# A mixture-of-experts encoder: the 64 slots of an expert block in rank order instead of a permuted order

## The chip, the cores and the metric

One core of a Trainium2 chip runs the whole program. The metric is the device time of one execution in microseconds (us), median of several runs. The kernel before takes 1612.18 us (three runs, 1612.14 to 1612.2).

## What is computed

An encoder trunk of two layers over 512 tokens of width 1024, in float32. Each layer has a mixer (layer 0: grouped attention and a convolution module, layer 1: differential attention) and then a hierarchical mixture of experts; the change touches only the latter. Its reference, cut to the core:

```python
g_val, g_idx = lax.top_k(softmax(xt @ w_group + b_group), 1)        # one of 4 groups
e_val, e_idx = lax.top_k(softmax(el_g), 2)                          # two of its 8 experts
gate = g_val[:, None] * e_val / sum(e_val)
...
def expert_block(args):
    xblk, e = args
    return (silu(xblk @ w1[e]) * (xblk @ w3[e])) @ w2[e]
...
y = zeros((N, D)).at[buf_tok].add(yb * buf_w[:, None])
```

Each of the 512 tokens goes to two experts, so a layer has 1024 pairs of token and expert over 32 experts. Routing the inputs that `setup_inputs()` gives through the reference gives these counts of tokens for experts 0 to 31:

- layer 0: 30 25 27 31 18 33 41 39 32 23 45 45 25 36 30 28 32 35 26 35 40 38 30 30 23 32 27 30 33 41 33 31
- layer 1: 24 7 36 24 30 26 1 12 29 0 105 151 3 30 28 62 1 1 4 6 3 1 16 6 179 16 2 44 119 17 28 13

## The kernel before, in words

**Blocks and slots.** The pairs of one expert are cut into blocks of SLOT = 64. An expert has one block up to 64 tokens, one more for each further 64, so layer 0 has 32 blocks and layer 1 has 38. Within a block a token has a rank (how many earlier tokens went to the same expert, modulo 64). The router on DVE (`router`, L1339) turns the rank into a slot: `slotsel` (L1422) is a one-hot matrix, 1 where the constant of slot s equals the token's rank. The constant is `slotrank` (L1619), `s % 4 * 16 + s // 4`: slot s holds rank 16 * (s % 4) + s // 4, so that rank r sits in slot 4 * (r % 16) + r // 16. PE multiplies this selection with token numbers (L767, L773), which yields two tables of row numbers, one column for each block: `idxI` for the gathers, `rowI` for the scatters. A slot without a token gets a row number beyond the bounds check, and its row isn't moved.

**A gather** (POOL, L1563) brings the rows of one block from `hn_dram` in HBM into `xg2`, 128 partitions of 512 floats: partition s holds the first half of slot s's row, partition 64 + s the second half (2048 bytes each). **A scatter** (L1575) writes the 128 half rows of `ysb` to `y_dram` in the same arrangement.

**One block on PE** (`experts`, L776): up-projections of the 64 rows with w1 and w3 (L813), while ACT (L1064) and DVE (L1468) make the gated hidden values; then transposes of these (L794, L795) and of the next block's gathered rows (L788), then the down-projection with w2 (L829). ACT copies the result (L1071), POOL scatters it.

**The order of the weights.** SP loads an expert's w1 and w3 (2048 KB each, `load_w13`, L428) and w2 (2048 KB, `load_w2`, L441) into a ring of RING = 3 experts. `refill` (L499) waits until the last block of expert e - 3 has done its up-projections, issues w1 and w3 of expert e, waits for its down-projections, and issues w2:

```python
sp.wait_ge(s_g1[l], done * 2)
...
sp.wait_ge(s_g2[l], done)
load_w2(l, s, e)
```

POOL issues gather b + 2 when the rows of block b + 1 have been copied to `xT`, then scatter b. Gathers and scatters go over DMA queue q0, weights over q1. All queues share the core's 16 DMA engines.

Of the kernel before, what the change touches and what calls it, by code (L numbers as in the profile page):

```python
# [11 lines left out]
P = 128  # L12
T, D = 512, 1024
TT, KD = T // P, D // P
# [10 lines left out]
SLOT = 64  # L25
# [8 lines left out]
C_COLS = {}  # L34
_at = 0
for _n, _w in (("ident", P), ("blk64", P), ("mean128", P), ("tri", P), ("ones", P), ("triexp", NE + 1),
               ("thr", 7), ("iota", SLOT), ("slotrank", SLOT), ("dia32", 32), ("tokg", 2 * TT), ("tokv", 2 * TT), ("half", 1), ("gath", 1), ("eps6", 1), ("eps5", 1),
               ("ropec", TT * HD), ("ropes", TT * HD)):
    C_COLS[_n] = (_at, _w)
    _at += _w  # L40
# [12 lines left out]
def build(nc, x, consts, params, bucket, norm_final, ev_w_in, ev_w_out, od_w_in, od_w_out, w1, w3, w2, out):  # L53
# [6 lines left out]
    ALU, ACT, AX = mybir.AluOpType, mybir.ActivationFunctionType, mybir.AxisListType.X  # L60

    ctx = ExitStack()
    with ctx:
# [38 lines left out]
        def cst(name):  # L102
            a, w = C_COLS[name]
            return CT[:, a:a + w]
# [72 lines left out]
        slotsel = tl.take("slotsel", [P, 8, SLOT])  # L177
# [39 lines left out]
        rk = keep2.take("rk", [P, 6, 8])  # L217
# [181 lines left out]
        def bcast(ap, n):  # L399

            return ap.unsqueeze(2).broadcast_to([ap.shape[0], ap.shape[1], n])
# [687 lines left out]
        def _(dve):  # L1089
# [249 lines left out]
            def router(l):  # L1339
# [8 lines left out]
                def link(ins):  # L1348

                    step[0] += 1  # L1350
                    ins.then_inc(s_v, 1)
                    dve.wait_ge(s_v, step[0])
# [21 lines left out]
                it = cst("iota")  # L1374
# [24 lines left out]
                for j in range(2):  # L1399
# [19 lines left out]
                link(dve.tensor_tensor(rk[:, 3, :], rk[:, 2, :], rk[:, 1, :], ALU.add))  # L1419
                link(dve.scalar_tensor_tensor(out=rk[:, 4, :], in0=rk[:, 1, :], scalar=-float(SLOT), in1=rk[:, 0, :],  # L1420
                                              op0=ALU.mult, op1=ALU.add))
                dve.tensor_tensor(slotsel[:, :, :], cst("slotrank").unsqueeze(1).broadcast_to([P, 8, SLOT]), bcast(rk[:, 4, :], SLOT), ALU.is_equal)  # L1422
                link(dve.tensor_tensor(blksel[:, :, :], it[:, 0:NBLK + 1].unsqueeze(1).broadcast_to([P, 8, NBLK + 1]), bcast(rk[:, 3, :], NBLK + 1), ALU.is_equal))
                dve.tensor_tensor(blkt[:, :, :], blksel[:, :, :], bcast(cst("tokg"), NBLK + 1), ALU.mult).then_inc(s_sel, 1)
                dve.wait_ge(s_idx, l + 1)
# [64 lines left out]
            for l in range(DEPTH):  # L1490
                (mixer0, mixer1)[l]()
                router(l)
                experts(l)
                combine(l)
# [106 lines left out]
def shape_constants():  # L1601
    import numpy as np

    c = np.zeros((P, C_W), np.float32)

    def put(name, value):
        a, w = C_COLS[name]
        c[:, a:a + w] = value

    p = np.arange(P)  # L1610
    put("ident", np.eye(P))
    put("blk64", (p[:, None] // 64 == p[None, :] // 64) / 64.0)
    put("mean128", 1.0 / P)
    put("tri", p[:, None] < p[None, :])
    put("ones", 1.0)
    put("triexp", p[:, None] < np.arange(NE + 1)[None, :])
    put("thr", SLOT * (1.0 + np.arange(7)))
    put("iota", np.arange(SLOT))
    put("slotrank", np.arange(SLOT) % 4 * (SLOT // 4) + np.arange(SLOT) // 4)  # L1619
    put("dia32", p[:, None] % 32 == np.arange(32)[None, :])  # L1620
    tok = p[:, None] + P * np.repeat(np.arange(TT), 2)[None, :]
    put("tokg", 2 * tok - 2 * T)
    put("tokv", 2 * tok + np.tile(np.arange(2), TT)[None, :] - 2 * T)
    put("gath", (2 * T + p // SLOT)[:, None])
    put("half", (4 * T + p // SLOT)[:, None])
    put("eps6", 1e-6)
    put("eps5", 1e-5)
    tok = np.arange(T)
    inv = 10000.0 ** (-np.arange(16) / 16.0)
    ang = np.concatenate([np.tile((tok // 64)[:, None] * inv, 2), np.tile((tok % 64)[:, None] * inv, 2)], axis=1)  # L1630
    sign = np.tile(np.repeat([-1.0, 1.0], 16), 2)
    put("ropec", np.cos(ang).reshape(TT, P, HD).transpose(1, 0, 2).reshape(P, -1))
    put("ropes", (np.sin(ang) * sign).reshape(TT, P, HD).transpose(1, 0, 2).reshape(P, -1))

    rel = np.arange(REL) - (T - 1)
    n = np.abs(rel)
    f = np.float32
    large = 8 + (np.log(np.maximum(n, 1).astype(f) / f(8)) / f(math.log(128 / 8)) * f(8)).astype(np.int32)
    bucket = np.where(rel > 0, 16, 0) + np.where(n < 8, n, np.minimum(large, 15))
    onehot = (np.arange(32)[:, None] == bucket[None, :]).astype(np.float32)  # L1640
    return c, np.ascontiguousarray(onehot[:, ::-1])
# [47 lines left out]
```

## Time and profile of the kernel before

| what | value |
|---|---|
| median of 3 runs | 1612.18 us |
| time of the profiled execution | 1614.38 us |
| its span, first to last instruction | 1612.5 us |
| expert phase of layer 0, first up-projection to last down-projection | 285 to 753 us |
| expert phase of layer 1 | 1100 to 1587 us |
| PE busy | 1401.8 us (87%) |
| bytes moved by DMA | 471.53 MB |

The profiled execution is 1.9 us longer than its span (what lies around it) and 2.2 us longer than the median of the unprofiled runs. The page cuts the span into 40 slices of 40.3 us: a digit is a busy share in tenths, and the GB/s row is what the 16 DMA engines moved together. The chain that ended last goes back from the last instruction to what released each step.

### The profile page before, as it was taken

Reading aid. Unit: us, or ns where it says so; the run is one execution under the profiler, and the core shown is the slowest. Engines: PE = TensorE matmul, PEld = TensorE weight load, DVE = VectorE, ACT = ScalarE, POOL = GpSimd, SP = SyncE. Lnnn points to the kernel's source line nnn. Section 1 sums busy time; section 2 is a strip of 40 time slices with the busy share of each in tenths; the row PEclk is TensorE's granted clock in tenths of the full one; section 3 lists DMA queues with packets and bytes.
Section 4 is the critical chain, followed back from the end, with each engine's and each line's share of the span. In section 5 each row is a group of like instructions: output and inputs, shape, how many; then the busy total and the mean of one; then the engine's idle time right before and its main releaser. Section 6 shows DMA issues by size and latency. Waiting matters only on the chain.

```text
span 1612.5 us, 26473 instructions
## 1 busy us (share of the span) xinstructions
PE 1401.8 (87%) x10102; PEld 868.5 (54%) x10103; DVE 448.8 (28%) x1031; ACT 502.6 (31%) x967; POOL 222.8 (14%) x344
## 2 busy tenths in 40 slices
PE   6998995998888879885799989968998999789993
PEld 5874684554444434443688645764554555445551
DVE  4344735111101010112433499351111111111114
ACT  4415743122122121222322378341222222212222
POOL 4020000121111111111000000101111122112211
PEclk9999997999999998998899999987999999999997
DMA  4313046699999999999233210676999899999995
GB/s 167 106 67 131 2 183 260 281 423 423 427 422 425 425 422 428 423 424 346 101 104 103 66 35 23 251 270 234 423 425 421 362 419 422 420 425 423 423 386 174
DMA packets 69173, 471.53 MB, mean 292 GB/s; under 512 B 10892, under 2 KB 12044, under 8 KB 35840
## 3 DMA queue, kind: packets, MB, share of 16 engines
q1 hardware_dynamic: 54720, 442.96, 67.3%
q0 software_dynamic: 11520, 17.35, 2.9%
q10 hardware_dynamic: 2880, 10.49, 1.7%
q8 instruction: 37, 0.61, 0.2%
q14 instruction: 16, 0.13, 0.0%
HBM read 465.98 MB, written 25.20 MB: 305 GB/s over the span
## 4 chain that ended last, share of the span: by engine, by line
PE 60%; DMA 28%; DVE 5%; ACT 2%; issue 2%; SPq 0%; POOL 0%; DVEq 0%; ACTq 0%; POOLq 0%
DMA w<-in_w 25%; PE bank L813 21%; PE bank L385 18%; PE bank L829 8%; PE bank L601 2%; DMA xg<-hn_dram,icol 1%; PE bank L685 1%; PE bank L697 1%; DVE hh L1468 1%; PE bank L661 1%; PE bank L650 1%; ACT sgate L1064 1%; DMA YG<-y_dram 1%; PE bank L545 1%; PE bank L794 1%
## 5 line engine op out<-in xcount | busy, mean ns | idle before, releaser
L813 PE MATMUL bank<-w,xT 128*64 128x256 f32 x4480 | 529.7, 397 | 77.7 <-DMA w<-in_w 75.5
L813 PEld LDWEIGHTS bank<-w,xT 128*64 128x64 f32 x4480 | 337.4, 144 | 292.3 <-issue 151.6
L1468 DVE TENSOR_TENSOR hh<-bank,sgate 64x256 f32<-64x256 f32 x140 | 59.6, 426 | 836.0 <-ACT sgate L1064 836.0
L829 PE MATMUL bank<-w,hT 128*64 128x512 f32 x1120 | 255.8, 598 | 0.4 <-ACT hT L1067 0.4
L1064 ACT ACTIVATE sgate<-bank 64x256 f32<-64x256 f32 x140 | 52.5, 375 | 464.4 <-PE bank L813 464.4
L829 PEld LDWEIGHTS bank<-w,hT 128*64 128x64 f32 x1120 | 74.3, 136 | 124.9 <-issue 120.3
L344 ACT ACTIVATE whi<-raw 128x512 fp32r<-128x512 f32 (+1 forms) x112 | 67.8, 615 | 165.7 <-PE bank L385 149.7
L1071 ACT ACTIVATE ysb<-bank 128x512 f32<-128x512 f32 x70 | 41.8, 597 | 238.3 <-PE bank L829 238.3
L352 DVE TENSOR_TENSOR wlo<-raw,whi 128x512 fp32r<-128x512 f32 (+1 forms) x112 | 77.5, 702 | 138.3 <-ACT whi L344 138.2
L1575 POOL DMA_INDIRECT y_dram<-ysb,rcol x70 | 71.6, 1023 | 189.4 <-ACT ysb L1071 189.4
L385 PE MATMUL bank<-whi,hi 128*128 128x512 f32 x224 | 90.6, 404 | 3.5 <-DVE wlo L352 3.5
L1064 ACT ACT_TABLE_LOAD x70 | 89.8, 1283 | 1.2
L1560 POOL COPY icol<-idxI 128x1 uint32 (+1 forms) x72 | 13.2, 183 | 551.4 <-DVE xT L1460 551.2
L385 PE MATMUL bank<-whi,lo 128*128 128x512 f32 x224 | 88.3, 394 | 0.0
L385 PE MATMUL bank<-wlo,hi 128*128 128x512 f32 x224 | 88.2, 394 | 0.0
L385 PE MATMUL bank<-hi,whi 128*128 128x512 f32 x208 | 81.7, 393 | 2.9 <-DVE lo L1117 2.9
L1563 POOL DMA_INDIRECT xg<-hn_dram,icol x72 | 75.2, 1044 | 56.2 <-POOL icol L1560 40.2
L385 PE MATMUL bank<-lo,whi 128*128 128x512 f32 x208 | 81.4, 391 | 0.0
L385 PE MATMUL bank<-hi,wlo 128*128 128x512 f32 x208 | 81.4, 391 | 0.0
L794 PE MATMUL bank<-CT,hh 128*128 128x128 f32 x140 | 45.9, 328 | 12.6 <-DVE hh L1468 12.2
L1067 ACT ACTIVATE hT<-bank 128x128 f32<-128x128 f32 x140 | 38.8, 277 | 57.5 <-PE bank L795 52.1
L1013 ACT ACTIVATE Pm<-Pm,nmx 128x512 f32<-128x512 f32 x64 | 45.7, 714 | 31.5 <-DVE nmx L1323 31.5
(225 smaller groups left out, 1378.2 us busy)
## 6 DMA issues: line engine op xcount, KB each, us to landing
w<-in_w SPq DMA_DIRECT2D x188, 2048.0 KB, 31.7
raw<-in_od_w_in SPq DMA_DIRECT2D x12, 1024.0 KB, 5.2
w<-in_w SPq DMA_DIRECT2D x8, 1024.0 KB, 23.7
raw<-in_ev_w_in SPq DMA_DIRECT2D x6, 1024.0 KB, 5.3
raw<-in_ev_w_out SPq DMA_DIRECT2D x4, 1024.0 KB, 8.3
hn_dram<-HN ACTq DMA_DIRECT2D x8, 512.0 KB, 3.2
YG<-y_dram SPq DMA_DIRECT2D x8, 512.0 KB, 6.1
YG<-y_dram ACTq DMA_DIRECT2D x8, 512.0 KB, 6.4
```

The lines of the kernel that those rows point to most:

```text
L344: act.activation(chunked(whi[:, u % 4, 0:w], G, False), chunked(raw[:, c % 2, k % 4, 0:w], G, True), ACT.Copy).then_inc(s_uhi, 1)
L352: dve.tensor_tensor(chunked(wlo[:, u % 4, 0:w], G, False), chunked(raw[:, c % 2, k % 4, 0:w], G, True), chunked(whi[:, u % 4, 0:w].bitcast ...
L385: last = pe.matmul(b, lhsT, rhs, start=(k == 0 and n == 0), stop=(k == KD - 1 and n == 2))
L794: pe.transpose(bank[:, 0:P], hh2[:, 2 * c * P:2 * c * P + P], ident)
L813: last = pe.matmul(B[(1, 4)[c]][j * SLOT:j * SLOT + SLOT, 0:HH], xT[:, k, :], W13[s][:, j, k, c * HH:c * HH + HH], start=k == 0, stop=k == ...
L829: last = pe.matmul(B[3][j * SLOT:j * SLOT + SLOT, :], hT[:, k, :], W2[s][:, k, j * 512:j * 512 + 512], start=k == 0, stop=k == FK - 1)
L1013: act.activation(Pm[:, n % 2, m, :], Pm[:, n % 2, m, :], ACT.Exp, bias=nmx[:, 2 * n % 64 + m:2 * n % 64 + m + 1], accum_out=ssum[:, 2 * n ...
L1064: act.activation(sgate[SLOT:P, c * HH:c * HH + HH], B[(1, 4)[c]][0:SLOT, 0:HH], ACT.Silu).then_inc(s_sg[l], 1)
L1071: act.activation(ysb[:, :], B[3][:, :], ACT.Copy).then_inc(s_yev[l], 1)
L1468: dve.tensor_tensor(hh[:, c * HH:c * HH + HH].rearrange("q (a p) -> q a p", a=2), B[(1, 4)[c]][SLOT:P, 0:HH].rearrange("q (p a) -> q a p", ...
L1563: pool.indirect_dma_start(out=xg2[:, :], out_offset=None, in_=hn_dram[l].rearrange("t (h c) -> (t h) c", h=2), in_offset=bass.IndirectOffs ...
L1575: pool.indirect_dma_start(out=y_dram[l], out_offset=bass.IndirectOffsetOnAxis(ap=rcol[:, :], axis=0), in_=ysb[:, :], in_offset=None, bound ...
```

## The change

The constant `slotrank` goes away and `slotsel` compares with `iota` (0, 1, 2, ..., 63): slot s holds the token of rank s. A block of n tokens so fills slots 0 to n - 1, where before it filled the first slot of every group of four, then the second, and so on. Everything else stays: the gathers still fetch half rows into all 128 partitions (slot s in partitions s and 64 + s), the scatters read the same partitions, and each engine's instructions and their order are the same, apart from the line numbers, which go down by one after L37. The table of constants has 64 columns fewer, so its load (L420) moves 1180 columns instead of 1244, and what lies behind it in SBUF begins 256 bytes earlier in each partition.

```diff
@@ -34,7 +34,7 @@
 for _n, _w in (("ident", P), ("blk64", P), ("mean128", P), ("tri", P), ("ones", P), ("triexp", NE + 1),
-               ("thr", 7), ("iota", SLOT), ("slotrank", SLOT), ("dia32", 32), ("tokg", 2 * TT), ("tokv", 2 * TT), ("half", 1), ("gath", 1), ("eps6", 1), ("eps5", 1),
+               ("thr", 7), ("iota", SLOT), ("dia32", 32), ("tokg", 2 * TT), ("tokv", 2 * TT), ("half", 1), ("gath", 1), ("eps6", 1), ("eps5", 1),
                ("ropec", TT * HD), ("ropes", TT * HD)):
@@ -1419,7 +1419,7 @@
-                dve.tensor_tensor(slotsel[:, :, :], cst("slotrank").unsqueeze(1).broadcast_to([P, 8, SLOT]), bcast(rk[:, 4, :], SLOT), ALU.is_equal)
+                dve.tensor_tensor(slotsel[:, :, :], it.unsqueeze(1).broadcast_to([P, 8, SLOT]), bcast(rk[:, 4, :], SLOT), ALU.is_equal)
@@ -1616,7 +1616,6 @@
     put("iota", np.arange(SLOT))
-    put("slotrank", np.arange(SLOT) % 4 * (SLOT // 4) + np.arange(SLOT) // 4)
     put("dia32", p[:, None] % 32 == np.arange(32)[None, :])
```

## Rows read from the trace of the kernel before

**Rows 1.** Page, parts 1 and 2: engines' busy shares, 40 slices of the span.
```profile
PE 1401.8 (87%) x10102; PEld 868.5 (54%) x10103; DVE 448.8 (28%) x1031; ACT 502.6 (31%) x967; POOL 222.8 (14%) x344
...
PEclk9999997999999998998899999987999999999997
DMA  4313046699999999999233210676999899999995
GB/s 167 106 67 131 2 183 260 281 423 423 427 422 425 425 422 428 423 424 346 101 104 103 66 35 23 251 270 234 423 425 421 362 419 422 420 425 423 423 386 174
```

**Rows 2.** Page, part 5: groups (line, engine, op, count, busy, mean ns, idle).
```profile
L1468 DVE TENSOR_TENSOR hh<-bank,sgate 64x256 f32<-64x256 f32 x140 | 59.6, 426 | 836.0 <-ACT sgate L1064 836.0
...
L1575 POOL DMA_INDIRECT y_dram<-ysb,rcol x70 | 71.6, 1023 | 189.4 <-ACT ysb L1071 189.4
...
L1563 POOL DMA_INDIRECT xg<-hn_dram,icol x72 | 75.2, 1044 | 56.2 <-POOL icol L1560 40.2
```

**Rows 3.** Waits, whole span: who waited for whom, us, times, longest.
```profile
PE bank L813 <- DMA w<-in_w: 75.5, 32, 3.7
```

**Rows 4.** Stretches of 20 us, first layer: engines' busy time, PEclk, DMA share, GB/s.
```profile
335.00:355.00 20.00, 19.83 (x170) 11.60 (x166) 2.12 (x5) 5.92 (x11) 3.47 (x5) 1.00 1.00 419
355.00:375.00 20.00, 19.67 (x151) 10.48 (x149) 2.51 (x5) 5.55 (x11) 4.90 (x8) 1.00 1.02 425
...
535.00:555.00 20.00, 16.50 (x108) 8.30 (x109) 1.91 (x4) 3.46 (x7) 3.87 (x7) 0.91 1.01 424
...
715.00:735.00 20.00, 16.20 (x134) 9.37 (x130) 1.97 (x4) 3.56 (x7) 2.44 (x4) 1.00 1.01 422
```

**Rows 5.** Chain that ended last, first layer: start us, us, what.
```profile
366.97 35.28 DMA w<-in_w
402.38 8.69 PE bank L813 x64
...
411.66 37.06 DMA w<-in_w
448.84 7.15 PE bank L813 x64
...
635.18 10.04 PE bank L813 x64
...
688.80 39.22 DMA w<-in_w
728.14 7.15 PE bank L813 x64
...
740.32 6.98 PE bank L813 x64
```

**Rows 6.** L813 on PE in 375 to 745 us: what ended its idle time.
```profile
  DMA w<-in_w: 54.1, 23
```

**Rows 7.** Stretches of 20 us, second layer.
```profile
1115.00:1135.00 20.00, 18.88 (x158) 10.97 (x155) 2.40 (x5) 5.72 (x10) 3.49 (x5) 1.00 1.01 422
...
1275.00:1295.00 20.00, 19.67 (x152) 10.41 (x150) 2.66 (x5) 5.97 (x11) 4.37 (x8) 1.00 0.73 290
...
1395.00:1415.00 20.00, 16.92 (x126) 9.52 (x124) 1.68 (x4) 3.56 (x7) 2.44 (x4) 0.91 1.02 425
...
1455.00:1475.00 20.00, 19.66 (x167) 11.65 (x163) 2.67 (x6) 4.44 (x10) 3.17 (x5) 1.00 1.02 425
```

**Rows 8.** Chain that ended last, second layer.
```profile
1187.32 6.93 PE bank L813 x64
...
1194.86 38.00 DMA w<-in_w
1232.98 7.15 PE bank L813 x64
...
1281.04 6.93 PE bank L813 x64
...
1364.76 6.93 PE bank L813 x64
...
1372.28 36.67 DMA w<-in_w
1409.08 8.81 PE bank L813 x64
...
1418.48 36.12 DMA w<-in_w
1454.73 7.15 PE bank L813 x64
```

**Rows 9.** L813 on PE in 1375 to 1455 us: what ended its idle time.
```profile
  DMA w<-in_w: 13.8, 6
```

**Rows 10.** Page, part 3: DMA queues (packets, MB, share of 16 engines).
```profile
q1 hardware_dynamic: 54720, 442.96, 67.3%
q0 software_dynamic: 11520, 17.35, 2.9%
```

**Rows 11.** Page, part 6: DMA issues (count, KB each, median us to landing).
```profile
w<-in_w SPq DMA_DIRECT2D x188, 2048.0 KB, 31.7
```

**Rows 12.** Tile xg (the gathers): who waited for it, issue to landing.
```profile
  PE bank L783: 12.2, 2
  DVE xT L1460: 10.6, 4
  PE bank L794: 0.4, 1
...
DMA to landing us min/median/max: 2.1/7.0/10.1
```

## The prediction

> **What bounds the kernel now.** I read the page first. In the 40 slices [rows 1] PE is busy 87% of the span, and in two long stretches, the expert phases of the two layers, the DMA digit is 9 and the engines move 418 to 431 GB/s. Both could be the bound there, so an average doesn't decide. The waits name a candidate: PE's up-projections waited 32 times for a weight transfer, 75.5 us together [rows 3]. Stretches show where. In layer 0 PE is nearly full up to 375 us (19.8 of 20 us), because three experts were loaded ahead; after that PE is busy about 16.4 of 20 us at a DMA share of 1.0 [rows 4], and 54.1 us of the waits lie there, 23 of them [rows 6]. The share of 1.0 says that the 16 DMA engines have work without a gap: this stretch runs at the pace of the transfers, not at PE's.
>
> The chain of waits says the same [rows 5]: a weight transfer of 35 to 39 us, one up-projection, the next transfer, and so on. A transfer of 2048 KB takes 4.9 us at 425 GB/s, yet lands 31.7 us after its issue [rows 11]: it stands in the queue behind those of the two experts before it. The turns go three experts at a time, from 402.38 to 728.14 us in seven turns: 325.76 / 21 = **15.51 us per expert**.
>
> Layer 1 has 38 blocks instead of 32, and is bound by both in turn: PE is full and the DMA share falls to 0.73 at 1275 to 1295 us, while at 1395 to 1415 us PE has 16.9 of 20 us [rows 7]. The chain enters the transfers three times, before the up-projections at 1232.98, 1409.08 and 1454.73 us; between 1232.98 and 1371.8 and after 1454.73 it is PE alone [rows 8].
>
> **The change part by part.** No instruction is added, removed or moved on any engine: one comparison on DVE (L1422) reads another constant. The load of the constants is 32 KB smaller; at 425 GB/s that is 0.08 us, once, before the first mixer: nothing. What changes is in which partitions the rows of a gather and a scatter lie, and so which of the 16 DMA engines moves them.
>
> *Price of a row.* An engine moves 425 / 16 = 26.6 GB/s [rows 4], so a half row of 2048 bytes costs it **0.077 us**. The share of queue q0 gives a bound from above: 2.9% of 1612.5 us is 46.8 us per engine for 17.35 MB / 16 = 1.084 MB, or 0.088 us for 2048 bytes, with the packets that carry next to nothing in it [rows 10]. I take 0.077. The count of q0's packets is 11520 for 72 gathers, 70 scatters [rows 2] and two stores of zeros, 80 for each, whatever its number of tokens; that doesn't change.
>
> *Which engine moves which rows.* No row names the engine. Every DMA here covers 128 partitions, so I take 8 for each of 16 engines; each half of the block (partitions 0 to 63 and 64 to 127) then has 8 engines. Three arrangements are possible in principle: groups of four partitions dealt in turn (an engine has slots 4e to 4e+3 and 32+4e to 35+4e), eight neighbours, or every 16th partition. The period tests them. Weights alone: 3 x 2.097 MB / 425 GB/s = 14.80 us per expert. To it comes what the most loaded engine has of gathers and scatters. From the token counts of layer 0, by the permuted order, the worst engine has 142 half rows in 32 blocks by the groups of four (the sum of n / 8 rounded up), 151 by the eight neighbours, 256 by every 16th partition. Twice that (gather and scatter) by 0.077 us, over 32 experts, gives 15.48, 15.53 and 16.03 us. Measured is 15.51: the third is out, the first two cannot be told apart by it. I take the groups of four. The packet records of the trace, which no view prints one by one, bear on it: in the second gather of layer 0 four packets were half filled, and each ran on an engine of its own, where eight neighbours would put them on two. My chance rests on that.
> The Trainium skill (DMA: Bandwidth & Descriptors, The descriptor swizzle) gives the same groups of four: partitions 0 to 3 and 32 to 35 on the first engine. No row here prints it.
>
> *Layer 0.* In the permuted order the worst engine's rows are n / 8 rounded up; in rank order the engine of slots 0 to 3 and 32 to 35 has 4 of every block and up to 4 more when n is over 32. For the many experts of 24 to 32 tokens that is 4 and 4: no change. For 18 or 23 it is 4 for 3, for 39 or 40 tokens 8 for 5. Summed over the 32 counts: 142 before, **169** after (the lightest engine: 114 before, 80 after). That is 27 rows, in gather and scatter 54; two of the scatters come after the last transfer on which the chain waits (728.14 us). So 52 x 0.077 = **4.0 us**. All of it lies on the path, since the queue never empties between 295 and 735 us [rows 4], a weight counts as landed only when its slowest engine is through, and the PE waits end at that landing. The engines that have fewer rows now run ahead, but nobody waits for them.
>
> *Layer 1.* The sum is 142 before and 180 after, 38 rows more; here only those count that lie before a landing on the chain [rows 8]. The gathers and scatters before the landing at 1232.9 us have 6 + 10 = 16 rows more on the worst engine (experts 0 to 3 and 7): 1.2 us. Then PE is the chain, and the transfers catch up: the share of 0.73 at 1275 us [rows 7] says that the queue ran empty, which clears what had piled up. From the up-projections' end at 1288 us it fills again. Before the landing at 1409.0 us lie 17 more rows (1.3 us), between that and the one at 1454.6 us some 9 (0.7 us). Experts of four to seven tokens are the cause there: 4 rows on that engine for 1. What comes after 1454.73 us is covered by PE, which waits no more. Sum **3.2 us**. The six waits there are 13.8 us in all [rows 9], so this is not at the edge of vanishing.
>
> *The gathers themselves.* A gather lands 7.0 us after its issue (2.1 to 10.1), and PE waited for one only 0.4 us beyond each layer's first [rows 12]. An engine still has the same number of packets per gather; four fuller ones cost at most 4 x 0.077 = 0.3 us more, in blocks of over 32 tokens. Cover: the gather is wanted 9.2 us after its issue in a PE-bound block. If that is gone, some ten blocks times 0.3 = 3 us. I take 0 and keep 3 for the range.
>
> *Clock.* The granted clock is 1.00 in full stretches and 0.91 and less where PE waits (2.4 GHz, for a part of them 1.2) [rows 4, 7]. An up-projection then takes up to 10.04 instead of 6.93 us [rows 5], which the queue of weights hides, except in the last two blocks of layer 0 (728.14 and 740.32, both at full clock now). If a slower piece falls there, 3 us more; for a luckier one nothing, since it is at full clock. I take 0.
>
> **The sum.** 4.0 + 3.2 = **7.2 us more**. The profiled execution (span 1612.5, its own time 1614.38 us) would be 1621.6, and the median, 2.2 us lower, **1619.4 us**, 0.45% over 1612.18. I count 0.2%, 3.2 us, as what a measurement can tell from no change.
>
> **The rivals.**
>
> *No change* (0.15). The transfers share one limit, so that only the bytes count, and these are the same; or an engine that isn't the one of slots 0 to 3 is the slowest already, for another reason, by several us per layer. Time 1612. Against the first: each stretch gives 418 to 431 GB/s whether PE is full or waits, and the period fits the worst engine (15.48), but the mean engine's 128 rows would give 15.42, only 0.09 us from the measured 15.51; so this test is weak.
> The Trainium skill (same page, Where 436 GB/s comes from) says that for transfers from HBM the HBM side binds, at about 358 GB/s; the trace has 425 [rows 4], so that limit isn't met here, and by it the change would cost nothing.
>
> *Faster* (0.04). The engines that lose rows are now the slowest. The engine of slots 28 to 31 and 60 to 63 goes from 114 to 80 rows. It sets the pace now if it is slower on weights by more than (142 - 114) x 0.154 = 4.3 us per layer. Time is won only from 8.5 us on, since the engine of slots 0 to 3 gains 4.2 us of delay; from 13.7 us on the whole 34 x 0.154 = 5.2 us is won in layer 0 and, in proportion, 4 in layer 1: 1603 us. Against it: the period would be 14.80 + 0.55 (its 114 rows) + 8.5 / 32 = 15.62 us at the least, and 15.78 for the full gain, not 15.51.
> The Trainium skill (same page, Latency and other measured facts) calls DMA engines 7 and 15 usually slower than the others, and by its swizzle those have these slots; no row here shows it.
> The arrangement by every 16th partition would also be faster (256 rows to 154), by 15.7 us in layer 0 alone, but the period speaks against it.
>
> *Much slower* (0.05). Eight neighbours per engine: rank order fills 4 of 8 engines with 8 rows each and leaves the others empty, 151 to 256 rows in layer 0: 105 x 0.154 = 16.2 us, and 155 to 243 rows in layer 1, about half of 13.6 us on the path: some 23 us, 1635.
>
> **How the numbers follow.** The forecast (0.76) has its own range: from 3.5 us (another engine is slower by about 1.5 us a layer already and is overtaken) to 10 us (all 65 rows on the path, 65 x 0.154), or 12 with late gathers or a slow last block. The range from 1614.5 to 1623.5 leaves out the faster cases (0.04), most of *no change* (0.12 of it) and the neighbours and the tail above (0.05), about 2 in 10. Faster 0.04; same 0.16 (*no change*, and a sliver of the forecast); slower 0.80.
>
> **What would show it.** Right: the period in layer 0's chain becomes 15.65 us (37 of the 52 rows come after the first of the seven turns: 15.51 + 37 x 0.077 / 21); layer 0's last down-projection ends 4 us later, while the phase's beginning stays; the waits L813 <- w grow from 75.5 to about 82 us; layer 1 grows by some 3 us at its three landings and not after the last; q0's packets stay 11520, the GB/s at share 1.0 the same. Wrong: a period of 15.5 or less, a DMA share under 1.0 in layer 0 with PE waiting, gathers that land after 9 us in the median, or a gain or loss outside the expert phases.

## The result and the profile after

The changed kernel takes **1620.14 us** (median of 7 runs, 1616.42 to 1621.92), the one before 1612.18 (7 runs, 1610.35 to 1616.11): a ratio of 1.0039, with a 95% interval of 1.0023 to 1.0055. The medians are 8.0 us apart, the ratio stands for 6.3 (3.7 to 8.9); 7.2 and 1619.4 us were forecast.

The page of the changed kernel, parts 1 to 3, beside [rows 1, 10]:

```profile
span 1618.2 us, 26473 instructions
...
PE 1402.9 (87%) x10102; PEld 867.4 (54%) x10103; DVE 449.1 (28%) x1031; ACT 502.5 (31%) x967; POOL 223.8 (14%) x344
...
PEclk9999996999989999998899999988999999999997
DMA  4313046799999999997333210666999899999985
GB/s 165 105 67 131 1 182 263 298 423 424 426 423 423 425 425 424 423 423 298 112 104 104 64 35 23 269 251 252 421 424 423 355 422 424 422 422 410 422 371 173
...
q0 software_dynamic: 11520, 17.35, 2.9%
```

The span is 5.7 us longer and PE's busy time nearly the same (1402.9 for 1401.8 us): what was added is waiting. Queue q0 has the same packets and bytes, and the rate in the full slices of layer 0 is 423 to 426 GB/s (422 to 428 before). So it is not more traffic. The waits, beside [rows 3]:

```profile
PE bank L813 <- DMA w<-in_w: 83.3, 34, 4.1
```

7.8 us more, about the 6.5 that I had named. Stretches of layer 0, with the same boundaries as [rows 4]:

```profile
335.00:355.00 20.00, 19.66 (x164) 11.44 (x162) 3.09 (x6) 5.83 (x12) 3.49 (x6) 1.00 1.00 418
...
535.00:555.00 20.00, 16.03 (x113) 7.89 (x110) 2.42 (x5) 3.54 (x8) 3.87 (x7) 1.00 1.00 422
...
715.00:735.00 20.00, 16.06 (x112) 8.81 (x110) 1.54 (x3) 3.18 (x6) 2.44 (x4) 0.85 1.01 422
```

PE is full at 335 us as before, and later waits at a DMA share of 1.0 to 1.01: the stretch is bound as before, by the transfers. The chain of layer 0, beside [rows 5]:

```profile
365.77 36.63 DMA w<-in_w
402.53 7.15 PE bank L813 x64
...
690.60 39.49 DMA w<-in_w
730.22 9.88 PE bank L813 x64
...
745.12 6.93 PE bank L813 x64
```

From 402.53 to 730.22 us it again makes seven turns of three experts: 327.69 / 21 = 15.60 us per expert, where it was 15.51: 0.09 us more, of 0.14 forecast (15.65). The chain of layer 1, beside [rows 8]:

```profile
1160.85 28.50 DMA w<-in_w
1189.47 7.15 PE bank L813 x64
...
1197.21 38.24 DMA w<-in_w
1235.58 7.15 PE bank L813 x64
...
1374.89 37.10 DMA w<-in_w
1412.12 7.15 PE bank L813 x64
...
1419.86 38.86 DMA w<-in_w
1458.85 8.83 PE bank L813 x64
...
1472.71 6.93 PE bank L813 x64
...
1580.35 6.93 PE bank L813 x64
```

It enters the transfers at 1235.58, 1412.12 and 1458.85 us, as before, and once more at 1189.47. Behind 1458.85 us it is PE alone, but the first up-projection there takes 8.83 us, where it took 7.15 [rows 8].

### The profile page after: what moved, and what is told of

It reads as the page before. It is cut to its first block, busy times and chain, and to the rows that moved or that the text cites. A ratio compares the mean times of both kernels' runs of the same rounds, so it can differ in the third digit from the quotient of the medians.

```text
span 1618.2 us, 26473 instructions
## 1 busy us (share of the span) xinstructions
PE 1402.9 (87%) x10102; PEld 867.4 (54%) x10103; DVE 449.1 (28%) x1031; ACT 502.5 (31%) x967; POOL 223.8 (14%) x344
## 4 chain that ended last, share of the span: by engine, by line
PE 58%; DMA 31%; DVE 5%; ACT 2%; issue 2%; SPq 0%; POOL 0%; ACTq 0%; DVEq 0%; POOLq 0%
DMA w<-in_w 27%; PE bank L813 20%; PE bank L385 18%; PE bank L829 7%; PE bank L601 2%; DMA xg<-hn_dram,icol 1%; PE bank L685 1%; PE bank L697 1%; PE bank L661 1%; PE bank L650 1%; DMA YG<-y_dram 1%; DVE hh L1468 1%; PE bank L545 1%; ACT sgate L1064 1%; PE bank L727 1%
## 5 line engine op out<-in xcount | busy, mean ns | idle before, releaser
L813 PE MATMUL bank<-w,xT 128*64 128x256 f32 x4480 | 531.8, 398 | 85.4 <-DMA w<-in_w 83.3
L813 PEld LDWEIGHTS bank<-w,xT 128*64 128x64 f32 x4480 | 338.3, 144 | 301.7 <-issue 161.2
```

The lines of the kernel that those rows point to most:

```text
L813: last = pe.matmul(B[(1, 4)[c]][j * SLOT:j * SLOT + SLOT, 0:HH], xT[:, k, :], W13[s][:, j, k, c * HH:c * HH + HH], start=k == 0, stop=k == ...
```

## The experiments

Each is measured beside the kernel before on the same chip. "Period" is the time per expert in layer 0's chain, over six or seven turns of three experts. The chains don't all enter and leave at the same experts, so I also read the stretch from the start of expert 9 to that of expert 30 from every run's timeline of PE: 15.51 us per expert before, 15.60 to 15.62 in the changed kernel (three profiles of each), and 15.64, 15.64, 16.03, 15.47, 15.52, 15.45, 15.16 and 15.24 in experiments 1 to 8. The periods below agree with these within 0.02 us.

### 1. The order alone, with the same table of constants

```diff
-    put("slotrank", np.arange(SLOT) % 4 * (SLOT // 4) + np.arange(SLOT) // 4)
+    put("slotrank", np.arange(SLOT))
```

> The order of the slots alone: the constant slotrank stays, with 0, 1, 2 ... in it, so the table of constants and all addresses are those of before. If the order is the whole change (my theory): the time of the changed kernel, 1620 us (1617 to 1622), 1.003 to 1.006 of before. If the smaller table or the addresses 256 bytes earlier had a part in it: nearer to 1612.

Measured: 1622.18 us (6 runs), ratio 1.0055 (1.0038 to 1.0071); the time is 0.2 us above what was expected, the ratio within it. Its chain:

```profile
372.67 7.15 PE bank L813 x64
...
701.31 7.15 PE bank L813 x64
```

328.64 / 21 = 15.65 us per expert. So the order of the slots is the change; neither the smaller table nor the addresses make the loss.

### 2. The reversed order

```diff
+    put("slotrank", SLOT - 1 - np.arange(SLOT))
```

> Slot s holds rank 63 - s, so the engines change roles: the one of slots 60 to 63 and 28 to 31 gets the 169 and 180 half rows, the one of slots 0 to 3 the 80 and 79. If all 16 engines are alike and the most loaded one sets the pace: as the changed kernel, 1620 us (1617 to 1623). If the engines of slots 28 to 31 and 60 to 63 are slower than others by themselves: more than that, by what they are slower (over 1624). If the engine of slots 0 to 3 is slow by itself and that made the loss: near 1612.

Measured: 1621.62 us (6 runs), ratio 1.0057 (1.004 to 1.0073). Its chain:

```profile
416.46 7.15 PE bank L813 x64
...
698.23 8.47 PE bank L813 x64
```

Six turns: 281.77 / 18 = 15.65 us, as in experiment 1; from expert 9 to expert 30 the two take 328.4 and 328.5 us. It makes no difference which engines get the many rows. The rival in which the engines of slots 28 to 31 and 60 to 63 are slow by themselves falls at the size that it needed (4.3 us per layer), and so does its mirror image.

### 3. An order that separates groups of four from eight neighbours

```diff
+    group = np.array([0, 8, 2, 10, 4, 12, 6, 14, 1, 9, 3, 11, 5, 13, 7, 15])
+    put("slotrank", 4 * np.argsort(group)[np.arange(SLOT) // 4] + np.arange(SLOT) % 4)
```

> An order that tells the two arrangements of partitions over engines apart. Ranks 0 to 3 in slots 0 to 3, 4 to 7 in slots 32 to 35, 8 to 11 in slots 8 to 11, 12 to 15 in slots 40 to 43, and so on. Engines with groups of four (4e to 4e+3 and 32+4e to 35+4e): the worst has 8 half rows of nearly every block, 256 and 243 instead of 142: +16 us in layer 0 (114 x 0.154 = 17.6 at most), +9 in layer 1, 1637 us (1632 to 1642), period in layer 0 near 16.0 us. Engines with eight neighbouring partitions: the worst has 169 and 180 instead of 151 and 155: +3 and +2, 1617 us, period 15.6. If the transfers share one limit and only bytes count: 1612.

Measured: 1642.18 us (5 runs), ratio 1.0175 (1.0154 to 1.0196), 28 us more than before by the ratio and at the upper end of what was expected. The gathers and scatters move the same bytes in the same packets (first fence, page part 3), yet the period is 336.70 / 21 = 16.03 us (second fence, chain):

```profile
q0 software_dynamic: 11520, 17.35, 2.9%
```

```profile
408.38 9.72 PE bank L813 x64
...
704.00 40.96 DMA w<-in_w
745.08 8.64 PE bank L813 x64
```

The arrangement in groups of four had asked for 16.0, eight neighbours for 15.6. Together with the changed kernel, which lost 8 us and not 23, this settles which rows share a limit. (That the limit is the DMA engine itself, and not something on its way to the memories that the same rows share, no run separates; "engine" stands for either.) Nor is it how full the packets are: in the packet records of the traces, which no view prints one by one, this order and the changed kernel have the same 4160 packets of two half rows and 128 of one, where the kernel before has 3508 and 1432. Stretches of 100 us of the same run show what the imbalance does:

```profile
395.00:495.00 100.00, 83.15 (x590) 45.02 (x586) 9.69 (x19) 19.51 (x37) 14.74 (x24) 0.91 1.01 425
...
595.00:695.00 100.00, 80.00 (x558) 42.82 (x554) 9.26 (x18) 19.13 (x36) 14.96 (x26) 0.91 0.99 411
```

In the last one the mean share of the engines falls to 0.99 and the rate to 411 GB/s, although PE is busy only 80 of 100 us. I read it so: the lightly loaded engines have run so far ahead that they stand idle at times, while the transfers still wait for the loaded ones. No view shows the engines one by one, but the same bytes at a lower rate speak against one limit common to all transfers.

### 4. Turned by the expert's number: the load balanced

The permuted order of before, turned by the number of the expert. In `router`:

```diff
+                count(dve.tensor_tensor(rk[:, 5, :].rearrange("p (t j) -> p t j", j=2), rk[:, 0, :].rearrange("p (t j) -> p t j", j=2), lohi[:, :, :], ALU.add))
...
-                link(dve.scalar_tensor_tensor(out=rk[:, 4, :], in0=rk[:, 1, :], scalar=-float(SLOT), in1=rk[:, 0, :],
+                link(dve.scalar_tensor_tensor(out=rk[:, 4, :], in0=rk[:, 1, :], scalar=-float(SLOT), in1=rk[:, 5, :],
                                               op0=ALU.mult, op1=ALU.add))
+                link(dve.tensor_scalar(rk[:, 0, :], rk[:, 4, :], float(SLOT), -float(SLOT), ALU.is_ge, ALU.mult))
+                link(dve.tensor_tensor(rk[:, 4, :], rk[:, 4, :], rk[:, 0, :], ALU.add))
```

> The permuted order of before, turned by the expert's number: rank r of expert e sits where rank (r + e) mod 64 sat, for three more small DVE operations in each router (two of them on the path, 0.2 us each). The worst engine then has 131 and 129 half rows instead of 142 and 142. If the worst engine's load sets the pace: -1.5 us in layer 0, -1.1 in layer 1, +0.8 for the operations: 1610.5 us (1609 to 1613), period 15.48 or less. If engine loads don't matter: 1613.

Measured: 1614.69 us (12 runs) beside 1613.13 for before in the same comparison (17 runs); ratio 1.0003 (0.9991 to 1.0016). Its chain:

```profile
401.96 7.15 PE bank L813 x64
...
726.90 10.03 PE bank L813 x64
```

The period is 324.94 / 21 = 15.47 us, as expected (15.48), but the time is not below before: a gain of 2 us less 0.8 us for the operations is not to be seen in runs that scatter by some us each way. As an improvement it is a miss.

### 5. and 6. The turned orders of the changed and of the paired kernel

These test whether the *sum* of an engine's rows counts or the fullest engine of *each* block. Both take the code of experiment 4 with another multiple of the expert's number and the subtraction of 64 repeated:

```diff
+                count(dve.scalar_tensor_tensor(out=rk[:, 5, :].rearrange("p (t j) -> p t j", j=2), in0=lohi[:, :, :], scalar=4.0,
+                                               in1=rk[:, 0, :].rearrange("p (t j) -> p t j", j=2), op0=ALU.mult, op1=ALU.add))
...
+                for _ in range(2):
```

(scalar 8.0 and range(4) in the paired one, with the constant of experiment 3.)

> Rank order turned by four slots per expert: rank r of expert e in slot (r + 4e) mod 64, for five more small DVE operations in each router (four on the path, 0.8 us per layer). Every single block still has 4 or 8 half rows on its worst engine, as the changed kernel, but the worst engine is another one from expert to expert: 145 and 138 in all instead of 169 and 180. If the load that an engine sums up over the experts sets the pace: as before, 1612 + 1.6, 1614 us (1611 to 1616), layer 0's period 15.5. If the most loaded engine of each block does (every transfer waits for its own worst engine): as the changed kernel, 1620 + 1.6, period 15.6 or more.

> The same for the paired order, turned by eight ranks per expert (nine more small DVE operations per router, 1.6 us per layer): every block has 8 half rows on its worst engine, the sum over the experts is 143 and 144 instead of 256 and 243. If the summed load sets the pace: the 28 us of the paired order are gone but for 3 us of DVE and 1 to 3 in layer 1: 1616 us (1613 to 1620), layer 0's period 15.5 instead of 16.03. If the worst engine of each block does: 1640 and more.

Measured: 1616.09 us and 1616.07 us (12 runs each) beside 1613.56 for before; ratios 1.0009 (0.9995 to 1.0022) and 1.0011 (0.9998 to 1.0024). The chains, first of rank order turned, then of the paired order turned:

```profile
418.35 7.15 PE bank L813 x64
...
697.78 7.15 PE bank L813 x64
```

```profile
373.66 7.15 PE bank L813 x64
...
698.08 7.15 PE bank L813 x64
```

279.43 / 18 = 15.52 and 324.42 / 21 = 15.45 us per expert. In the paired order every block still gives its worst engine 8 half rows, and of the 28 us all but 2 are gone, since from one expert to the next it is another engine. So a transfer doesn't wait for the imbalance of its own moment: what counts is the load that one engine sums up while the queue of weights is never empty. The sum doesn't give the last hundredths: with 143 half rows on the worst engine, against 142 in the kernel before, the period is 0.06 us shorter, and why is open.

### 7. and 8. The price of a row

The kernel before, with all row numbers of the gathers (first) or of the scatters (second) beyond the bounds. The gathers' version leaves out the fetching of the tokens' rows, so the experts work on other data; the scatters' leaves out the storing of the results, and adds rows of `hn_dram` in their place.

```diff
-    put("gath", (2 * T + p // SLOT)[:, None])
+    put("gath", (4 * T + p // SLOT)[:, None])
```

```diff
-    put("half", (4 * T + p // SLOT)[:, None])
+    put("half", (8 * T + p // SLOT)[:, None])
...
-                sp.dma_start(YG[:, 2 * t, :], y_dram[l][4 * t * P:4 * (t + 1) * P, :].rearrange("(p j h) n -> p j (h n)", j=2, h=2)[:, 0, :]
+                sp.dma_start(YG[:, 2 * t, :], hn_dram[l][t * P:t * P + P, :]
```

(and the same in the load by ACT, L1074.)

> Kernel before, but every gather's row numbers lie beyond the bounds check, so the gathers move no rows and the experts compute with what stands in xg2; packets, waits and order stay. Price of a gathered row on the worst engine: with 0.077 us the period in layer 0 falls by 142 x 0.077 / 32 = 0.34 us, from 15.51 to 15.17; layer 0 -10 us, layer 1 -4 to -7, 1597 us (1593 to 1600). If rows are moved beside the weights for nothing: period 15.5 and 1612.

> Kernel before, but every scatter's row numbers lie beyond the bounds check, so the scatters move no rows, and the combination at the layer's end reads hn_dram in the place of y_dram. Price of a scattered row: if it equals a gathered one, period 15.17 and 1597 us (1593 to 1600), as without gathered rows. If writes to HBM are dearer than reads: less. If a scattered row costs the weights nothing: period 15.5.

Measured: 1602.94 us (ratio 0.992, 0.9893 to 0.9947) and 1594.97 us (0.9879, 0.9849 to 0.991), 4 runs each. Queue q0 and the chain, first without gathered rows, then without scattered ones:

```profile
q0 software_dynamic: 11680, 8.98, 1.7%
...
400.39 7.15 PE bank L813 x64
...
718.74 8.83 PE bank L813 x64
```

```profile
q0 software_dynamic: 11520, 8.98, 1.8%
...
401.52 7.15 PE bank L813 x64
...
721.51 7.15 PE bank L813 x64
```

The periods are 318.35 / 21 = 15.16 and 319.99 / 21 = 15.24 us; 15.17 was expected of both. Of the times, for which 1593 to 1600 us was expected, the first is a miss. The worst engine is relieved of 142 / 32 = 4.44 half rows per expert, so a gathered one costs 0.35 / 4.44 = 0.079 us, a scattered one 0.27 / 4.44 = 0.061, and the mean of the two is 0.070. In experiment 3 it has 16 instead of 8.9 per expert, and 0.52 us more: 0.073. Each of the two prices rests on one profile, but their periods are 0.08 us apart, and those of three profiles of one kernel 0.01. The packets themselves don't show the difference: one of two half rows takes 159 ns in the median where only scatters move rows, 160 ns where only gathers do. Where it arises is open. The whole times are no measure here: since layer 0 computes other values, layer 1 routes its tokens differently (71 blocks instead of 70 in all in the first).

### 9. to 12. Two more profiles of each kernel

> The kernel before, for a second profile. If the full clock after the last wait for a weight (728.14 and 1454.73 us in the first profile, 7.15 us each) was luck: one of the two up-projections slower here, 8.8 to 10 us. If it belongs to this kernel: both 7.15 again. From the first up-projection of layer 0 to that of expert 30: 443.0 us within 0.7; in layer 1 to expert 24's 354.7 within 1.

> The kernel before, a third profile: the same is expected as of its second, 443.0 us to expert 30 in layer 0 and 354.7 us to expert 24 in layer 1.

> The changed kernel, for a second profile. By the load of the worst engine 446 to 447 us to expert 30 in layer 0, and 356.7 to 358 to expert 24 in layer 1. If the slower clock behind the last wait is luck: not slow in one of the layers; if it belongs to the longer waits: slow in both again (9.9 and 8.8 us in the first profile).

> The changed kernel, a third profile: the same is expected as of its second, 446 to 447 us to expert 30 in layer 0 and 356.7 to 358 us to expert 24 in layer 1.

Times of the stretches in three profiles of each kernel (us, in the order in which they were taken, from the starts and ends of L813's groups in the timeline of PE):

| stretch | before | changed | difference of the means |
|---|---|---|---|
| start of the span to layer 0's first up-projection | 285.11, 286.89, 285.71 | 284.01, 283.54, 285.42 | -1.6 |
| layer 0, expert 0 to the start of expert 30 | 443.03, 442.84, 443.32 | 446.21, 446.74, 446.07 | +3.3 |
| from there to the end of the last up-projection | 19.13, 19.37, 22.05 | 21.81, 22.02, 21.81 | +1.7 |
| from there to layer 1's first up-projection | 352.75, 351.00, 349.41 | 350.10, 349.52, 349.73 | -1.3 |
| layer 1, expert 0 to the start of expert 24 | 354.71, 355.82, 355.64 | 356.72, 357.59, 357.37 | +1.8 |
| from there to the end of the last up-projection | 126.73, 126.73, 126.73 | 128.41, 128.41, 128.41 | +1.7 |
| from there to the end of the span | 31.07, 31.16, 31.42 | 30.95, 29.98, 30.23 | -0.8 |

The sum is +4.8 us (the spans are 1613.5 and 1618.3 us in the mean), and +7.2 without the first and the last row. The first row lies ahead of all that the order of slots touches, and in the profiles of all kernels here it varies from 283.5 to 287.5 us; its -1.6 I take for luck. The -0.8 of the last row is not explained.

The stretch up to the landings of layer 0 repeats in each kernel within 0.7 us, so what differs there is the kernels, not luck. Its seven turns repeat better still: 325.76, 325.77 and 325.71 us before, 327.69, 327.90 and 327.95 in the changed kernel.

The one of layer 1 is a mixture. From the start of expert 19 to that of expert 24, where PE waits for every landing, it takes 75.8 us in all three profiles of before and 77.4 in all three of the changed kernel (77.2 and 77.4 in experiments 1 and 2, 75.7 to 76.3 in the balanced orders of experiments 4 to 6): +1.6 us, and firm. Up to the start of expert 10 the means are 0.8 us apart, but single profiles of one kernel differ by up to 1.4. Between the two, the up-projection of expert 10 ran at the lower clock in two of three profiles of before and in one of three of the changed kernel, which moves all that follows by 1.6 to 1.8 us. For this reason the whole stretch doesn't put the other runs in the order of their load: 355.0 us in experiment 2, 357.8 in experiment 5.

The stretch behind expert 24's start is firm too. The timeline of PE shows what it is; each line has the start and the duration of an up-projection and the wait before it. First the second profile of before (experts 30 of layer 0 and 22, 23 and 24 of layer 1), then the first profile of the changed kernel (experts 30 and 24), then its third (experts 22, 23 and 24):

```profile
729.73 7.13 PE L813 MATMUL bank<-w,xT 128*64 128x256 f32 x64 [1.68 <-DMA w<-in_w]
...
1425.29 7.13 PE L813 MATMUL bank<-w,xT 128*64 128x256 f32 x64 [1.18 <-DMA w<-in_w]
...
1440.52 8.81 PE L813 MATMUL bank<-w,xT 128*64 128x256 f32 x64 [3.05 <-DMA w<-in_w]
...
1455.92 7.13 PE L813 MATMUL bank<-w,xT 128*64 128x256 f32 x64 [1.54 <-DMA w<-in_w]
```

```profile
730.22 9.86 PE L813 MATMUL bank<-w,xT 128*64 128x256 f32 x64 [3.77 <-DMA w<-in_w]
...
1458.85 8.81 PE L813 MATMUL bank<-w,xT 128*64 128x256 f32 x64 [3.95 <-DMA w<-in_w]
```

```profile
1429.36 8.81 PE L813 MATMUL bank<-w,xT 128*64 128x256 f32 x64 [3.54 <-DMA w<-in_w]
...
1444.30 7.13 PE L813 MATMUL bank<-w,xT 128*64 128x256 f32 x64 [1.08 <-DMA w<-in_w]
...
1460.40 8.81 PE L813 MATMUL bank<-w,xT 128*64 128x256 f32 x64 [3.93 <-DMA w<-in_w]
```

PE waited 1.54 us for expert 24 of layer 1 in the kernel before, which then ran at full clock for its 7.13 us. In the changed kernel PE waited 3.95 us, and expert 24 took 8.81. The stretch of 20 us around it, of the changed kernel, shows that this is the clock:

```profile
1455.00:1475.00 20.00, 15.99 (x116) 9.21 (x118) 1.54 (x3) 5.06 (x8) 3.24 (x5) 0.91 1.01 423
```

The granted clock is 0.91 of 2.4 GHz, so 1.2 GHz for a part of it, where it was 1.00 [rows 7]. All three profiles of each kernel agree: 7.13 us after 1.53 to 1.54 us of waiting, 8.81 after 3.91 to 3.95.

The transfers alone don't make the wait 2.4 us longer. In this stretch PE takes turns: a slow up-projection (8.81 us) leaves a short wait behind it, a fast one (7.13) a long one. In the kernel before the slow ones are experts 21 and 23, in the changed kernel 20, 22 and 24; the two part at expert 20, which PE awaited for 2.8 to 2.9 us before and then ran at full clock, and for 3.2 us in the changed kernel and then ran slow. Of the 2.4 us, 1.7 are there because expert 23 was fast; the transfers were later by the other 0.7. I read it so that the later landings moved the slow turn onto the last landing, where it is on the path; shown is the sequence, which all three profiles of each kernel have, and experiments 1 and 2 as the changed kernel. It doesn't take the load of rank order: of the balanced orders, experiments 4 and 5 lose 1.5 us in the last stretch as well, and experiment 6 nothing. Nor does the length of the wait decide alone: expert 24 took 8.81 us after 1.98 us of waiting in experiment 3, and 7.13 after 1.94 in experiment 6.

In layer 0 the order of the slots doesn't decide it. Expert 30 ran at full clock in two of three profiles of before (in the first after a wait of 3.63 us) and slow in the third,

```profile
729.03 10.09 PE L813 MATMUL bank<-w,xT 128*64 128x256 f32 x64 [3.59 <-DMA w<-in_w]
```

and slow in all three of the changed kernel, though experiment 1, with the same order of slots, had it at full clock, and experiment 2 too. What is lost there is given back ahead of layer 1: the profiles with a slow expert 30 have the short stretches in the fourth row of the table (349.4 to 350.1 us, the others 351.0 to 352.8), and its third and fourth rows together differ by 0.4 us. Why it is given back was not followed up.

## Why the prediction was right, point by point

*What bounds the kernel.* Right for the load: its time went where the DMA share is 1.0 and PE waits, and not into the mixers or the gathers. Into PE's own work went the 1.7 us of layer 1's clock, below. A gather still makes PE wait only 0.5 us beyond the first of each layer.

*Which engine moves which rows.* I took groups of four, against eight neighbours and against a common limit. Experiment 3 shows it, with 16.03 us per expert where 16.0 was asked for, and experiments 5 and 6 show that the sum per engine counts. The packet records bear the groups out as well, with two corrections. The gather with four half-filled packets is the first of layer 0 (expert 0, 30 tokens) and not the second, whose 25 tokens leave 14. And the kept records name no engine: what they show is that its first 16 packets with rows in them, which start within 0.71 us, are all full, one for each engine, where with eight neighbours two engines would begin with a half-filled one. The period of the kernel before spoke only against the third arrangement; between the other two my test was as weak as I had said. The Trainium skill (DMA: Bandwidth & Descriptors, The descriptor swizzle) has the same groups; experiment 3 agrees with them.

*No engine is special.* The faster rival rested on slow engines; experiment 2 refutes it at this size: the mirrored load gives 1621.62 us. The Trainium skill (same page, Latency and other measured facts) calls engines 7 and 15 usually slower; these runs don't show it.

*Price of a row.* 0.077 us was taken; 0.070 is measured as the mean of gather and scatter, 0.079 and 0.061 apart. The step that treated both alike is a little off: a scattered row costs less.

*Layer 0 and layer 1.* Forecast 4.0 and 3.2 us, both from the load; up to the last landings the profiles have 3.3 and 1.8. With 0.070 us the 52 and 42 rows would be 3.6 and 2.9. So the count of layer 0 holds, though in the seven turns, where 37 of the rows lie, the changed kernel takes only 2.1 us more (0.10 per expert) where 2.8 was forecast; experiments 1 and 2 take 2.8 and 2.6 more. In layer 1 the landings from expert 19 on have 1.6 us where 2.0 was forecast for the last two on the chain, and the one of expert 10 has 0.8 where 1.2 was, the latter no more than the profiles scatter. The rest of the gap to 1.8 is expert 10's clock, which happened to be slower in two profiles of before and in one of the changed kernel.

*Clock.* Here the sum missed a term. I took 0 and left 3 us for the range as bad luck in layer 0. In layer 0 it isn't tied to the order of the slots, and the loss, 1.7 us in the mean, is given back but for 0.4 before layer 1. In layer 1, which I had not looked at, it isn't luck between these two kernels: the next up-projection behind the last landing loses 1.7 us to the lower clock in every profile of the changed kernel and in none of before, and behind it PE is the chain, so nothing covers it.

*The total.* That it comes so close is partly luck. Up to the last landings the profiles have 5.1 us where 7.2 was forecast. The clock behind layer 1's last landing adds 1.7 that I had at zero, and the stretches between the layers 0.4. The first and the last stretch of the span were shorter by 2.4, which leaves 4.8 us between the spans. The unprofiled runs have 6.3 us, and their interval of 3.7 to 8.9 holds any of these sums.

*Changes taken at zero.* The smaller table and the moved addresses are zero within what experiment 1 can tell (1622.18 us with the old table, 1620.14 without).

## What to carry to other kernels

Where weights stream through all DMA engines without a gap, a gather or scatter of rows is not free, and its price is set by the engine that has most of it: count the rows of each engine over the whole stretch, not over one transfer. An order of rows that fills partitions from the bottom gives the first groups of partitions more in every block that isn't full; interleaving the ranks over the groups, or turning the order from block to block, costs a constant or a few small operations and takes it away. Where PE runs in turn at the full and at the lower clock while it waits for transfers, look at which turn falls on the last up-projection that waits: behind it PE is the bound, and a small delay well ahead of it cost 1.7 us here.

## What was not expected of the hardware

A half row scattered to HBM costs the weights less than one gathered from it (0.061 and 0.079 us for 2048 bytes on an engine, from one profile each), though the packets of both take the same 0.16 us for two half rows. And imbalance that changes from block to block is absorbed almost wholly: with 8 half rows on the worst engine of every block, but another engine each time, the period was 15.45 us, against 16.03 with always the same ones.
